# Last two weight slabs of the two token-major projections taken row block by row block, and the small per-block steps moved by one

**Profiler page.** The page is one execution under the profiler, slowest core; times in us unless marked ns, Lnnn a source line. Parts: engine busy times, 40 slices in busy tenths (PEclk is TensorE's granted clock), DMA queues, the critical chain, the costliest instruction groups (busy, mean ns, idle before and its releaser), DMA issues.

```text
span 4394.7 us, 65591 instructions; the slowest of 8 cores (4383.3 to 4394.7 us)
## 1 busy us (share of the span) xinstructions
PE 3851.0 (88%) x21416; PEld 1844.3 (42%) x21416; DVE 2011.5 (46%) x2927; ACT 1692.2 (39%) x3565; POOL 1015.4 (23%) x827
## 2 busy tenths in 40 slices
PE   0457499999999999999999999999999999999796
PEld 0013244444444444444444444444444444444443
DVE  0014355455455554544555455554454545545342
ACT  0013244444434353535344444434353435343332
POOL 4002122221304131313122131403131313122130
PEclk9777699999999999999999999999999999999797
DMA  9954543434453535343443544453435344443547
GB/s 128 165 203 123 116 143 135 168 134 164 144 173 130 174 129 173 121 168 135 152 161 135 174 142 163 137 180 126 172 120 177 130 163 141 153 142 122 161 142 232
DMA packets 176882, 664.94 MB, mean 151 GB/s; under 512 B 20454, under 2 KB 26982, under 8 KB 173686
## 3 DMA queue, kind: packets, MB, share of 16 engines
q1 hardware_dynamic: 174780, 633.98, 42.6%
q0 software_dynamic: 1776, 26.77, 4.9%
HBM read 647.83 MB, written 66.35 MB: 163 GB/s over the span
## 4 chain that ended last, share of the span: by engine, by line
PE 79%; DVE 5%; DMA 5%; issue 4%; ACT 3%; another core or an unknown queue 3%; DVEq 0%; SPq 0%; ACTq 0%
PE ps L314 31%; PE ps L560 20%; PE ps L527 8%; PE ps L341 5%; PE ps L366 4%; DVE ps L1055 2%; PE ps L276 2%; PE ps L296 1%; DMA sb_G<-w_ada_r 1%; PE ps L428 1%; PE ps L376 1%; DMA sb_xst<-xp 1%; ACT sb_xn L621 1%; DVE sb_xres L1063 1%
## 5 line engine op out<-in xcount | busy, mean ns | idle before, releaser
L314 PE MATMUL ps<-sb_hTt,sb_ring 128*128 128x512 bf16 (+1 forms) x7072 | 1520.0, 371 | 49.9 <-ACT sb_G L668 25.0
L560 PE MATMUL ps<-sb_ring,sb_G 128*128 128x512 bf16 (+1 forms) x4160 | 971.1, 387 | 47.9 <-DVE sb_xres L1063 41.0
L314 PEld LDWEIGHTS ps<-sb_hTt,sb_ring 128*128 128x128 bf16 x7072 | 664.2, 100 | 810.1 <-issue 73.0
L560 PEld LDWEIGHTS ps<-sb_ring,sb_G 128*128 128x128 bf16 (+1 forms) x4160 | 404.1, 99 | 534.7 <-issue 100.8
L1311 POOL TENSOR_TENSOR sb_G<-sb_G 128x512 bf16<-128x512 bf16 (+1 forms) x272 | 277.8, 1022 | 967.4 <-ACT sb_G L839 935.3
L527 PE MATMUL ps<-sb_ring,sb_catT 128*128 128x512 bf16 (+1 forms) x2080 | 462.2, 380 | 27.7 <-DVE sb_xres L1063 18.6
L839 ACT ACTIVATE sb_G<-ps,sb_vecs 128x512 bf16<-128x512 f32 (+1 forms) x544 | 347.8, 661 | 235.6 <-PE ps L314 231.8
L1091 DVE TENSOR_TENSOR sb_G<-sb_G 128x512 bf16<-128x512 bf16 (+1 forms) x272 | 203.3, 747 | 346.6 <-ACT sb_G L839 346.6
L527 PEld LDWEIGHTS ps<-sb_ring,sb_catT 128*128 128x128 bf16 (+1 forms) x2080 | 199.8, 98 | 286.7 <-issue 61.5
L1297 POOL TENSOR_TENSOR sb_xres<-sb_xres,sb_gbb 128x1024 f32<-128x1024 f32 (+1 forms) x65 | 152.6, 2348 | 679.6 <-DVE sb_xn L902 627.5
L752 ACT ACTIVATE sb_ynb<-sb_ytm 128x512 bf16<-128x512 f32 (+1 forms) x136 | 85.7, 630 | 553.6 <-DVE sb_ytm L1009 553.6
(11 more groups left out here) (137 smaller groups left out, 3992.1 us busy)
## 6 DMA issues: line engine op xcount, KB each, us to landing
sb_ring<-wff_b SPq DMA_DIRECT2D x544, 512.0 KB, 3.9
sb_ring<-win_b SPq DMA_DIRECT2D x238, 512.0 KB, 3.8
sb_ring<-wout_b SPq DMA_DIRECT2D x136, 512.0 KB, 3.7
sb_xst<-xp SPq DMA_DIRECT2D x64, 512.0 KB, 4.3
sb_xres<-xp SPq DMA_DIRECT2D x64, 512.0 KB, 5.5
y_p<-sb_xres SPq DMA_DIRECT2D x64, 512.0 KB, 5.7
sb_G<-w_ada_r SPq DMA_DIRECT2D x12, 2048.0 KB, 9.8
wff_b<-wff_r POOLq DMA_DIRECT2D x32, 512.0 KB, 43.8
```

Source lines behind the costliest of these rows:

```text
L314: ins = e.matmul(pt[:, 0:t.T], lhsT=wv[:, kc, jj * 128:(jj + 1) * 128], rhs=h[:, kc, 0:t.T], start=kc == 0, stop=kc == 7)
L560: ins = e.matmul(pt[0:t.RQ, :], lhsT=aT[:, kc, b * 128:b * 128 + t.RQ], rhs=wv[:, k4, :], start=kc == 0, stop=kc == 31)
```

**Old kernel.**

- time, median of 3 runs (lowest to highest): 4402.85 us (4400.4 to 4404.55)
- profiled execution: 4396.2 us, slowest core's span 4394.7 us
- TensorE matmul busy: 3851.0 us (88%)
- VectorE, ScalarE, GpSimd busy: 2011.5, 1692.2, 1015.4 us
- second MLP projection (L560): 4160 matmuls, 971.1 us
- output projection (L527): 2080 matmuls, 462.2 us
- chain that ended last: PE 79%, DVE 5%, DMA 5%, issue 4%, ACT 3%
- mean granted TensorE clock: 0.955 to 0.957 of full speed on the eight cores

**Reference program.**

```python
h = rms_norm(x, norm_mix_w) * (1.0 + sc1) + sh1
u, z, xbc, dt_raw = jnp.split(h @ w_in, [...], axis=-1)
ya, new_pool = pool_mixer(u, pool_hist, pos0, pool_w, pool_b, pool_scale)
yb, new_conv, new_h = ssd_mixer(z, xbc, dt_raw, conv_hist, h0, ...)   # Mamba-2 chunked scan
x = x + g1 * (jnp.concatenate([ya, yb], axis=-1) @ w_out)             # w_out 2048 x 1024
h = rms_norm(x, norm_ffn_w) * (1.0 + sc2) + sh2
f = jnp.square(jax.nn.relu(h @ w_ff1 + b_ff1)) @ w_ff2 + b_ff2        # w_ff2 4096 x 1024
x = x + g2 * f
# after the one layer: y = rms_norm(x, final_norm_w)
```

**Patch.** In both projections the last two half slabs are now taken together: row block 0 gets its last eight matmuls, then row block 1, and so on, so the four groups end one after another instead of inside the last half slab. Each of these row blocks is one step of `between` in the MLP, and VectorE does one `res_add` in each of steps 44 to 47 and 60 to 63 instead of all four after step 47 and after step 63. All SSD pieces move one step later, and the two `norm_T` move from steps 40 and 56 to 45 and 60. The number of matmuls and of bytes is the same.

```diff
--- before.py
+++ after.py
@@ -224,18 +224,18 @@
     slab_at = {}
 
 
-    PIECES = ((0, "decay"), (2, "bc"), (4, "seg0"), (6, "seg1"), (8, "y0"), (10, "st0"),
-              (12, "y1"), (17, "out"))
+    PIECES = ((1, "decay"), (3, "bc"), (5, "seg0"), (7, "seg1"), (9, "y0"), (11, "st0"),
+              (13, "y1"), (18, "out"))
     BLOCK_STEPS = 15
 
-    SAMPLE_PIECES = ((0, "decay"), (2, "bc"), (3, "seg0"), (5, "seg1"), (7, "y0"), (9, "st0"),
-                     (10, "y1"), (14, "out"))
+    SAMPLE_PIECES = ((1, "decay"), (3, "bc"), (4, "seg0"), (6, "seg1"), (8, "y0"), (10, "st0"),
+                     (11, "y1"), (15, "out"))
 
     def pieces_at(t, u):
         at = PIECES if t.isp else SAMPLE_PIECES
         return [(p, b) for b in range(4) for o, p in at if BLOCK_STEPS * b + o == u]
 
-    NORM_AT = {40: 0, 56: 1}
+    NORM_AT = {45: 0, 60: 1}
 
 
     def pe_program(e):
@@ -511,24 +511,36 @@
                         ins.then_inc(s("out_T"), 1)
 
         def wout(t):
+            def part(n, b, hs, w):
+                wv = w[:, :].rearrange("p (k n) -> p k n", k=4)
+                key = ("wout", t.t, n, b)
+                pt = group(key, "dve") if hs == 0 else bank(dense.bank[key])
+                for k4 in range(4):
+                    kc = 4 * hs + k4
+                    ins = e.matmul(pt[0:t.RQ, :], lhsT=catT[:, kc, b * 128:b * 128 + t.RQ], rhs=wv[:, k4, :],
+                                   start=kc == 0, stop=kc == 15)
+                if hs == 3:
+                    group_end(key, ins)
+                return ins
+
             for n in range(2):
-                for hs in range(4):
+                for hs in range(2):
                     j, w = slab("wout", 4 * n + hs)
-                    wv = w[:, :].rearrange("p (k n) -> p k n", k=4)
                     if hs == 0:
                         q.wait_ge(s("ev_dve"), evd["pw", t.t, 7])
-                    if hs == 2:
-                        q.wait_ge(s("cat_y"), 4 * t.t + 4)
                     for b in range(t.NB):
-                        key = ("wout", t.t, n, b)
-                        pt = group(key, "dve") if hs == 0 else bank(dense.bank[key])
-                        for k4 in range(4):
-                            kc = 4 * hs + k4
-                            ins = e.matmul(pt[0:t.RQ, :], lhsT=catT[:, kc, b * 128:b * 128 + t.RQ], rhs=wv[:, k4, :],
-                                           start=kc == 0, stop=kc == 15)
-                        if hs == 3:
-                            group_end(key, ins)
-                    slab_end(j, None if hs == 3 else ins)
+                        ins = part(n, b, hs, w)
+                    slab_end(j, ins)
+
+                j2, w2 = slab("wout", 4 * n + 2)
+                j3, w3 = slab("wout", 4 * n + 3)
+                q.wait_ge(s("cat_y"), 4 * t.t + 4)
+                for b in range(t.NB):
+                    ins = part(n, b, 2, w2)
+                    if b == t.NB - 1:
+                        slab_end(j2, ins)
+                    part(n, b, 3, w3)
+                slab_end(j3, None)
 
         def mlp(t, nxt, nxt2):
 
@@ -546,26 +558,44 @@
                 for jj in feature_pair(t, "wff1", i, "ff1", 2 * i, hTt[1]):
                     between(u)
                     u += 1
+            def part(n, b, hs, w):
+                wv = w[:, :].rearrange("p (k n) -> p k n", k=4)
+                key = ("ff2", t.t, n, b)
+                pt = group(key, "dve") if hs == 0 else bank(dense.bank[key])
+                for k4 in range(4):
+                    kc = 4 * hs + k4
+                    ins = e.matmul(pt[0:t.RQ, :], lhsT=aT[:, kc, b * 128:b * 128 + t.RQ], rhs=wv[:, k4, :],
+                                   start=kc == 0, stop=kc == 31)
+                if hs == 7:
+                    group_end(key, ins)
+                return ins
+
             for n in range(2):
-                for hs in range(8):
+                for hs in range(6):
                     j, w = slab("wff2", 8 * n + hs)
-                    wv = w[:, :].rearrange("p (k n) -> p k n", k=4)
                     q.wait_ge(s("sq_pool"), 16 * t.t + 2 * hs + 2)
                     q.wait_ge(s("sq_dve"), 16 * t.t + 2 * hs + 2)
                     for b in range(t.NB):
-                        key = ("ff2", t.t, n, b)
-                        pt = group(key, "dve") if hs == 0 else bank(dense.bank[key])
-                        for k4 in range(4):
-                            kc = 4 * hs + k4
-                            ins = e.matmul(pt[0:t.RQ, :], lhsT=aT[:, kc, b * 128:b * 128 + t.RQ], rhs=wv[:, k4, :],
-                                           start=kc == 0, stop=kc == 31)
-                        if hs == 7:
-                            group_end(key, ins)
+                        ins = part(n, b, hs, w)
                         if b == t.NB - 1:
-                            slab_end(j, None if hs == 7 else ins)
+                            slab_end(j, ins)
                         if b % 2 == 1:
                             between(u)
                             u += 1
+
+                j6, w6 = slab("wff2", 8 * n + 6)
+                j7, w7 = slab("wff2", 8 * n + 7)
+                q.wait_ge(s("sq_pool"), 16 * t.t + 16)
+                q.wait_ge(s("sq_dve"), 16 * t.t + 16)
+                for b in range(t.NB):
+                    ins = part(n, b, 6, w6)
+                    if b == t.NB - 1:
+                        slab_end(j6, ins)
+                    part(n, b, 7, w7)
+                    if b == t.NB - 1:
+                        slab_end(j7, None)
+                    between(u)
+                    u += 1
             for k in range(u, 80):
                 between(k)
 
@@ -1093,10 +1123,10 @@
                 between(m)
             for u in range(32, 80):
                 between(u)
-                if u == 47 or u == 63:
-                    n = 0 if u == 47 else 1
+                if 44 <= u < 48 or 60 <= u < 64:
+                    n, b = (0 if u < 48 else 1), u % 4
                     q.wait_ge(s("g2_load"), gate_count(t.t))
-                    for b in range(t.NB):
+                    if b < t.NB:
                         res_add(t, "ff2", g2b, n, b)
                 if u == 63:
                     for b in range(t.NB):
```

**After the run.** New time over old: 0.9657, so faster.

The changed kernel takes 4248.11 us, median of 4 runs (4243.76 to 4266.56), against 4402.83 us; the ratio is 0.9657, 95% interval [0.9628, 0.9686], or 155 us less. The profiled execution took 4246.7 us, its slowest core's span is 4244.7 us.

What follows compares the result with a forecast made beforehand. TensorE was taken to bound the kernel where the change acts, so vanished waits come off the time: 57 + 43 + 19 + 20 = 139 us, less some 15: 4403 - 124 = 4279 us, 8 in 10 between 4245 and 4325.

Steps and rivals of the forecast that it cites:

- The state matmul's wait: State matmul L456 waits 56.8 us for VectorE's sum L1006; norm_T behind y1 gives pst1 a long-free bank: 57 us won.
- The change of column half: Second MLP projection: wait plus slow matmuls cost some 4 us in each of 16 prompt tiles, 64 us; 43 us won.
- VectorE can keep pace with row blocks: Second MLP projection: one res_add lasts 1.55 us, a row block about 1.8 us; 1.3 us per tile left standing.
- One step later covers the decay's wait for a_t: Decay matmul waits 20.2 us in 16 waits, about 1.3 us each; a step more of 1.8 us covers it.
- The output projection wins 19 us: Output projection: same wait at the change of column half, with nothing else on VectorE; 18.6 us won.
- 15 us off for new collisions in the banks and for slabs wanted in pairs: Deduction of some 15 us from the sum, for new shared-bank collisions and slabs wanted and released in pairs.

**Why the prediction was right, and which of its terms were off.**

The kernel went from 4402.83 to 4248.11 us (ratio 0.9657 [0.9628, 0.9686]); forecast was 4279 us, 4245 to 4325, so the time came out just inside the lower end. The main cause: TensorE, busy almost throughout, waited in every prompt tile for PSUM banks that VectorE had not emptied, and the change takes 7.06 us of a tile's second MLP projection away (73.49 to 66.43 us in the median), 105 of the 150 us between the two traces. 25 us more came from the first MLP projection (some 21 of them through the change), 16 us from the output projection.

- **The state matmul's wait goes because the norm transposes leave the bank rotation between the pieces st0 and y1: right.** It was 1.80 us of idle time, 1.97 us from start to start, and is gone. With the transposes alone moved the kernel took 4340.5 us (0.9871 [0.985, 0.9892]). With nothing moved, but two banks skipped after the first transpose, that wait alone vanished and its twin stayed (list of waits 29.4 instead of 56.8 us). So the bank number is the cause, not VectorE's load. The forecast's 57 us fits what was measured (57 us with the transposes alone moved) by some luck: it summed the idle times of 31 waits, two of which lie ahead of the first output projection, which starts no earlier without them (525.0 us with the transposes alone moved, 524.9 before); the other 29 are worth 1.97 us each.
- **The change of column half costs 4 us per tile, of which 1.3 us stays: right.** The stall was 4.45 us in the tile read, 4.44 on average of 15 tiles, and 1.29 us is left. The forecast counted sixteen slow matmuls into the stall, without saying why they were slow. The trace has twelve of them at a granted clock of 0.50, 1.2 GHz, behind idle times of 2.21 and 0.45 us: 4.05 us against 2.59 at 2.4 GHz. The Trainium skill, "TensorE: Matmul & The Clock Gate", section "A second HAM failure mode: psum-queue depth-cycling", tells of a kernel whose small idle times between groups, as it cycles through PSUM banks, make the clock swing between half and full; this trace agrees, with a granted clock of 0.98 before and 1.00 after over the stage of the tile read. But the swing is not where the time went: VectorE freed a bank only every 1.47 us, and in three tiles of the run with the transposes alone moved the clock stayed at 1.00 behind the same wait, and the sixteen matmuls took 5.27 us, with 0.45 us of waiting ahead of each of the last three groups of four, against 5.33 us in a tile where the clock fell. The banks account for 4.20 us of the stall, the clock for some 0.24 us per tile, 4 us in all. The projection's busy time on the page, 24.9 us lower (971.1 to 946.2), is for the most part waiting time that slow matmuls had filled.
- **VectorE can keep pace with row blocks, if its own queue lets it: right, and more decisive than said.** Before, VectorE stood idle for 2.55 us ahead of a mask that needed matmuls issued after the last row block, and the res_adds stood behind it. With the scan's pieces alone moved a step, so that the mask stands behind the res_adds, the stage took 71.79 instead of 73.49 us. With the changed order of matmuls and the res_adds bunched again, the kernel took 49 us more, as the decay and the norm eviction stood ahead of them. The Trainium skill, "PSUM — Partial Sum Buffer", section "Engine vs sequencer instructions", calls VectorE's queue strict FIFO; the trace agrees: the finished sum was left until 1428.50 us, when the mask (1428.16 to 1428.58 us) was all but through.
- **One step later covers the decay's wait for a_t: right.** 65.87 to 64.52 us per tile, 1.35 us, some 21 us in all; forecast 20. The other 3.8 of the 24.9 us between the traces lie in the last prompt tile, where this stage takes 71.6 to 75.7 us in the kernels that leave it alone.
- **The output projection wins 19 us: near.** 29.31 to 27.63 us in the median tile, 1.68 x 16 = 27 us, of which 15.6 us are seen, as weights were waited for 5.7 us longer and the stage was longer than its median in six of the 17 tiles.
- **15 us off for new collisions in the banks and for slabs wanted in pairs: mis-sized.** There is no new wait for banks in the steady tiles beyond the 1.29 us already counted, and weights cost the 5.7 us just named; whether the pairs or the faster TensorE made these longer stays open. The terms stood at 139 us, the deduction made 124 of it, and 155 us was measured.

The parts don't add up: alone the transposes won 4.11, the pieces 1.70 and the rows 4.42 us per tile of the second MLP projection, 10.23 together, the whole 7.06. The pieces' 1.70 lies within the rows' 4.42 (the same stall); and 1.29 us of the stall is back in the whole, where the first norm eviction (1.36 us) and the decay (1.22 us) stand between the second and the third res_add. That this eviction is what keeps the rest is read from the order of VectorE's queue and wasn't tried alone.

**What to carry to other kernels.**

When a matmul waits for a bank, ask which earlier holder the rotation gave it, and whether that holder's release hangs on something issued only just before: two tiles taken in between can turn a free bank into a wait on the newest result. To free accumulators early, both sides must move: the producer has to end its groups one by one, and the consumer's reads must stand in its queue ahead of work that needs the producer's later results. Price such a wait by the next full-pace instruction, not by the idle column, which here held 41 us of a stall worth at least 67 us (4.44 us on average of 15 tiles). And before slow matmuls behind a wait are called a second cost, look for the same wait at full clock: here they took the place of further waits.

**What the runs showed of the hardware that was not expected.**

Behind a bank wait of 2.21 us TensorE's granted clock fell from 2.4 to 1.2 GHz in the middle of a stage that otherwise ran at 1.00, in 15 of the 16 prompt tiles of the kernel before (the last one waited 2.00 us and stayed at 1.00). The same wait did not always end so: with the norm transposes alone moved the clock stayed at 1.00 in three of the fifteen tiles with it, and with two banks skipped in seven. What tells these tiles apart is open. It did not fall behind any of the 29 single waits of 1.80 us at the state matmul (in the tile read, 24 matmuls followed in 5.18 us), nor behind waits of 1.64, 0.45 and 0.39 us at the change of column half with the pieces alone moved.

The fall cost little. With two banks skipped, TensorE took 7.76 us from the last piece ahead of the wait to the next one in the seven tiles at full clock, and 7.76 to 8.33 us in the eight others: at full clock it waited for each of the three later banks. What a slow clock does here is to hide waits: the list shows 0.45 us once and slow matmuls in place of 0.45 us three times. The median matmul is 379 ns in both kernels; only the mean (387 to 380 ns) and the windows show the slow clock.
